# Hybrid block on one core: spreading the running sums of the scan by a picking column over rows of three rounded parts

### What does this kernel compute?

```python
a = (dt * a_coef).reshape(b, nc, q, SSD_GROUPS, SSD_REP).transpose(0, 1, 3, 4, 2)
a_cum = jnp.cumsum(a, axis=-1)
...
causal = jnp.tril(jnp.ones((q, q), dtype=bool))
lmat = jnp.exp(jnp.where(causal, a_cum[..., :, None] - a_cum[..., None, :], -jnp.inf))
cb = jnp.einsum('bclgn,bcsgn->bcgls', cc, bc)
y_diag = jnp.einsum('bcgrls,bcsgrp->bclgrp', cb[:, :, :, None] * lmat, xdt)
```

### What was edited?

The running sums of a chunk, three copies of the 32 heads side by side, are turned once by four products into rows (head on the partition, token along the row) in PSUM bank 7. VectorE rounds them into three parts of the rounded type on 96 partitions, RT: the sum, the rest, and the rest of that. PICK holds one column per head, with ones in the three partitions of that head. A product of PICK's column, broadcast as the weights, with RT then spreads the running sums of a head in both directions, 256 columns. A bank now holds both directions of two heads in place of one direction of four, and lowered, exps and decayed follow that order.

```diff
--- before.py
+++ after.py
@@ -234,6 +234,8 @@
         DEC = take(12, SH)
         NAC = take(4, SH)
         SW = at(cond_at, 6, SH)
+        RT = take_r("sum_rows", 2, 2, P)
+        PICK = take_r("pick", SH)
         assert place["at"] <= arena_n
         CBM = RSTD.rearrange("p (a b c) -> p a b c", a=2, b=2)
         S = HT.rearrange("p a b -> p (a b)")[:, 0:2048].rearrange("p (a b) -> p a b", a=4)
@@ -297,6 +299,7 @@
         acum_ready, cbm_ready, xd_ready, ys_ready = (sem(n) for n in ("acum_ready", "cbm_ready", "xd_ready", "ys_ready"))
         dt_exp_in, dt_exp, a_ready, dec_raw, dec_ready, sw_ready = (
             sem(n) for n in ("dt_exp_in", "dt_exp", "a_ready", "dec_raw", "dec_ready", "sw_ready"))
+        rows_raw, rows_ready = sem("rows_raw"), sem("rows_ready")
         z_done, conv_done, xbc_silu, xtr_ready, xtr_done = (
             sem(n) for n in ("z_done", "conv_done", "xbc_silu", "xtr_ready", "xtr_done"))
         xw_ready, st_ready, s0_done, s1_done, cb_ready = (
@@ -731,6 +734,15 @@
                                          start=n == 0, stop=n == len(terms) - 1)
                 last.then_inc(dec_raw, 1)
 
+            def sum_rows():
+
+                pe.wait_ge(acum_ready, 1)
+                for col in range(4):
+                    d, c = divmod(col, 2)
+                    last = pe.matmul(psum[0:3 * SH, 7, (2 * c + d) * P:(2 * c + d + 1) * P],
+                                     YO[:, 2, 3 * SH * col:3 * SH * (col + 1)], ident, start=True, stop=True)
+                last.then_inc(rows_raw, 1)
+
             def to_tokens(tile):
 
                 pe.wait_ge(xbc_silu, tile + 1)
@@ -746,6 +758,8 @@
                 project(U_XBC + i, i % 2, (2 * (i % 2), 2 * (i % 2) + 1), T if i < 10 else L, free)
                 if i == 1:
                     decay_sums()
+                if i == 3:
+                    sum_rows()
                 for tile in (2 * i - 2, 2 * i - 1):
                     if 0 <= tile < 20:
                         to_tokens(tile)
@@ -759,14 +773,14 @@
 
                 g, u = divmod(v, 4)
                 c, half = divmod(u, 2)
-                for d in range(2):
-                    n = 2 * v + d
+                for q in range(2):
+                    n = 2 * v + q
                     if n >= 2:
                         pe.wait_ge(mm_ready, n - 1)
-                    for h in range(4):
-                        head = REP * g + 4 * half + h
-                        last = pe.matmul(psum[:, 5 + d, h * P:(h + 1) * P],
-                                         ACUM[:, 2 * d + c, head:head + 1].broadcast_to([P, P]), ident,
+                    for h in range(2):
+                        head = REP * g + 4 * half + 2 * q + h
+                        last = pe.matmul(psum[:, 5 + q, :].rearrange("p (d h l) -> p d h l", d=2, h=2)[:, :, h, :],
+                                         PICK[0:3 * SH, head:head + 1].broadcast_to([3 * SH, P]), RT[0:3 * SH, c, :, :],
                                          start=True, stop=True)
                     last.then_inc(seg_ready, 1)
 
@@ -842,6 +856,7 @@
                 last.then_inc(grb_ready, 1)
 
             pe.wait_ge(sw_ready, 1)
+            pe.wait_ge(rows_ready, 1)
             seg(0)
             state_sums(0, range(4))
             chunk_products(0)
@@ -1237,12 +1252,13 @@
 
                 g, u = divmod(v, 4)
                 c, half = divmod(u, 2)
-                for d in range(2):
-                    act.wait_ge(min_ready, 2 * v + d + 1)
-                    for h in range(4):
-                        head = REP * g + 4 * half + h
-                        view = psum[:, 5 + d, h * P:(h + 1) * P]
-                        last = act.activation(view, view, ACT.Exp, bias=NAC[:, 2 * d + c, head:head + 1])
+                for q in range(2):
+                    act.wait_ge(min_ready, 2 * v + q + 1)
+                    for d in range(2):
+                        for h in range(2):
+                            head = REP * g + 4 * half + 2 * q + h
+                            view = psum[:, 5 + q, (2 * d + h) * P:(2 * d + h + 1) * P]
+                            last = act.activation(view, view, ACT.Exp, bias=NAC[:, 2 * d + c, head:head + 1])
                     last.then_inc(ex_ready, 1)
 
             def states_out(g):
@@ -1746,6 +1762,8 @@
             st.inc(dve.tensor_copy(DEC[:, 0:4, :], ACUM[:, 0:4, :]))
             st.inc(dve.tensor_scalar(NAC, ACUM[:, 0:4, :], -1.0, None, ALU.mult))
             st.inc(dve.tensor_copy(DEC[:, 6:8, :], ACUM[:, 4:6, :]))
+            st.inc(dve.tensor_copy(YO[:, 2, 0:12 * SH].rearrange("p (a r h) -> p a r h", a=4, r=3),
+                                   ACUM[:, 0:4, :].unsqueeze(2).broadcast_to([P, 4, 3, SH])))
             for n, (total, own) in enumerate(((4, 0), (5, 3), (10, 6), (10, 7), (11, 8), (11, 9))):
                 last = dve.tensor_tensor(DEC[:, (4, 5, 8, 9, 10, 11)[n], :], ACUM[:, total, :], ACUM[:, own, :], ALU.subtract)
                 if n < 5:
@@ -1760,7 +1778,22 @@
                 if n < 5:
                     st.inc(last)
             last.then_inc(sw_ready, 1)
-            for tile in range(7, 24):
+            for tile in range(7, 10):
+                conv_tile(tile)
+            dve.wait_ge(rows_raw, 1)
+            picked = YO[0:3 * SH, 1, 0:SH]
+            rest = YO[:, 0, :]
+            st.inc(dve.tensor_tensor(picked, ident[0:3 * SH, 0:SH], ident[0:3 * SH, SH:2 * SH], ALU.add))
+            rows = RT[:].rearrange("p c d l -> p (c d l)")
+            st.step(dve.tensor_copy(rows[0:3 * SH], psum[0:3 * SH, 7, :]))
+            st.inc(dve.tensor_tensor(PICK[0:3 * SH], picked, ident[0:3 * SH, 2 * SH:3 * SH], ALU.add))
+            st.step(dve.tensor_tensor(rest[0:3 * SH], psum[0:3 * SH, 7, :], rows[0:3 * SH].bitcast(F32), ALU.subtract))
+            st.inc(dve.tensor_copy(rows[SH:2 * SH], rest[SH:2 * SH]))
+            st.step(dve.tensor_copy(rows[2 * SH:3 * SH], rest[2 * SH:3 * SH]))
+            st.step(dve.tensor_tensor(rest[2 * SH:3 * SH], rest[2 * SH:3 * SH], rows[2 * SH:3 * SH].bitcast(F32),
+                                      ALU.subtract))
+            dve.tensor_copy(rows[2 * SH:3 * SH], rest[2 * SH:3 * SH]).then_inc(rows_ready, 1)
+            for tile in range(10, 24):
                 conv_tile(tile)
 
             heads = lambda ap: ap.rearrange("p (h d) -> p h d", d=SPD)
@@ -1792,11 +1825,12 @@
 
                 g, u = divmod(v, 4)
                 c, half = divmod(u, 2)
-                for d in range(2):
-                    dve.wait_ge(seg_ready, 2 * v + d + 1)
-                    view = psum[:, 5 + d, :].rearrange("p (h l) -> p h l", h=4)
-                    own = ACUM[:, 2 * d + c, REP * g + 4 * half:REP * g + 4 * half + 4]
-                    dve.tensor_tensor(view, view, own.unsqueeze(2).broadcast_to([P, 4, P]), ALU.min)\
+                for q in range(2):
+                    dve.wait_ge(seg_ready, 2 * v + q + 1)
+                    view = psum[:, 5 + q, :].rearrange("p (d h l) -> p d h l", d=2, h=2)
+                    head = REP * g + 4 * half + 2 * q
+                    own = ACUM[:, c:4:2, head:head + 2]
+                    dve.tensor_tensor(view, view, own.unsqueeze(3).broadcast_to([P, 2, 2, P]), ALU.min)\
                        .then_inc(min_ready, 1)
 
             def decayed(v):
@@ -1805,11 +1839,11 @@
                     dve.wait_ge(yd_ready, v - 1)
                 if v % 4 == 0:
                     dve.wait_ge(cbm_ready, v // 2 + 2)
-                for d in range(2):
-                    dve.wait_ge(ex_ready, 2 * v + d + 1)
-                    dve.tensor_tensor(MM[:, v % 2, d, :].rearrange("p (h l) -> p h l", h=4),
-                                      psum[:, 5 + d, :].rearrange("p (h l) -> p h l", h=4),
-                                      CBM[:, v % 4 // 2, d, :].unsqueeze(1).broadcast_to([P, 4, P]), ALU.mult)\
+                for q in range(2):
+                    dve.wait_ge(ex_ready, 2 * v + q + 1)
+                    dve.tensor_tensor(MM[:, v % 2, :, 2 * q * P:(2 * q + 2) * P].rearrange("p d (h l) -> p d h l", h=2),
+                                      psum[:, 5 + q, :].rearrange("p (d h l) -> p d h l", d=2, h=2),
+                                      CBM[:, v % 4 // 2, :, :].unsqueeze(2).broadcast_to([P, 2, 2, P]), ALU.mult)\
                        .then_inc(mm_ready, 1)
 
             def off_scaled(g, c):
```

### What does the profiler show before the change?

How to read it: one execution, slowest core, us unless ns; L and a number is a source line. 1 busy time by engine, 2 the same in 40 slices (tenths; PEclk the granted TensorE clock), 3 DMA queues, 4 the chain that set the end, 5 groups by cost and what they waited for, 6 DMA issues and landing times.

```text
span 2139.1 us, 26278 instructions
## 1 busy us (share of the span) xinstructions
PE 2034.1 (95%) x10068; PEld 1676.1 (78%) x10068; DVE 1504.5 (70%) x1520; ACT 1113.2 (52%) x1107; POOL 95.7 (4%) x133
## 2 busy tenths in 40 slices
PE   5999999999897999788899999999999999999997
PEld 3877778888786988667797888888888888888886
DVE  4767557643455355655548889898988989798985
ACT  3343242222123424434337777777777767777774
POOL 0000001000110000143000000000000000000000
PEclk9999989999998889999989999999999999999998
DMA  9422326532563422300057999999999999999992
GB/s 336 149 88 97 130 79 196 186 98 88 197 224 122 155 66 79 117 2 1 20 198 272 377 358 367 339 358 367 359 365 337 364 369 364 347 350 366 364 366 96
DMA packets 245246, 487.47 MB, mean 228 GB/s; under 512 B 9104, under 2 KB 86032, under 8 KB 245008
## 3 DMA queue, kind: packets, MB, share of 16 engines
q1 hardware_dynamic: 233616, 443.97, 58.4%
q0 software_dynamic: 11520, 41.95, 5.7%
HBM read 484.84 MB, written 1.05 MB: 227 GB/s over the span
## 4 chain that ended last, share of the span: by engine, by line
PE 89%; DVE 5%; ACT 4%; issue 2%; DMA 1%; SPq 0%; DVEq 0%; ACTq 0%
PE psum L476 26%; PE psum L477 25%; PE psum L478 25%; PE psum L768 1%; PE psum L955 1%; PE psum L455 1%; PE psum L623 1%; PE psum L781 1%; PE psum L636 1%; ACT psum L1245 1%; ACT dense_hi L1092 1%; PE psum L925 1%; ACT buffer L1077 1%; DMA buffer<-xT 1%; PE psum L939 1%
## 5 line engine op out<-in xcount | busy, mean ns | idle before, releaser
L1980 DVE TENSOR_TENSOR weight_lo<-buffer,weight_hi 128x2048 fp32r<-128x2048 f32 x336 | 767.9, 2290 | 116.1 <-ACT weight_hi L1322 115.0
L1322 ACT ACTIVATE weight_hi<-buffer 128x2048 fp32r<-128x2048 f32 x336 | 644.3, 1920 | 250.3 <-PE psum L478 250.3
L1454 DVE TENSOR_TENSOR dense_lo<-buffer,dense_hi 128x2048 fp32r<-128x2048 f32 x76 | 174.9, 2301 | 274.7 <-ACT dense_hi L1092 273.9
L476 PE MATMUL psum<-weight_hi,slots_hi 128*128 128x512 f32 x896 | 354.5, 396 | 1.8 <-issue 1.1
L478 PE MATMUL psum<-weight_hi,slots_lo 128*128 128x512 f32 x896 | 349.6, 390 | 0.0
L477 PE MATMUL psum<-weight_lo,slots_hi 128*128 128x512 f32 x896 | 348.8, 389 | 0.0
L476 PE MATMUL psum<-h_hi,dense_hi 128*128 128x512 f32 (+1 forms) x808 | 308.7, 382 | 20.2 <-DVE h_lo L1426 18.1
L477 PE MATMUL psum<-h_lo,dense_hi 128*128 128x512 f32 (+1 forms) x808 | 306.4, 379 | 0.0
L478 PE MATMUL psum<-h_hi,dense_lo 128*128 128x512 f32 (+1 forms) x808 | 304.7, 377 | 0.0
L1092 ACT ACTIVATE dense_hi<-buffer 128x2048 fp32r<-128x2048 f32 x76 | 145.3, 1911 | 282.5 <-PE psum L478 282.5
L476 PEld LDWEIGHTS psum<-h_hi,dense_hi 128*128 128x128 f32 x808 | 156.1, 193 | 55.0 <-issue 21.0
(11 more groups left out here) (261 smaller groups left out, 2418.0 us busy)
## 6 DMA issues: line engine op xcount, KB each, us to landing
buffer<-moe_w_gate SPq DMA_DIRECT2D x112, 1024.0 KB, 7.0
buffer<-moe_w_up SPq DMA_DIRECT2D x112, 1024.0 KB, 7.2
buffer<-moe_w_down SPq DMA_DIRECT2D x112, 1024.0 KB, 7.2
buffer<-ada_rows POOLq DMA_DIRECT2D x80, 512.0 KB, 4.7
buffer<-ssd_w_in SPq DMA_DIRECT2D x20, 1024.0 KB, 5.2
buffer<-ffn_w_gate SPq DMA_DIRECT2D x11, 1024.0 KB, 5.5
buffer<-ffn_w_up SPq DMA_DIRECT2D x11, 1024.0 KB, 5.2
buffer<-ab_w_in SPq DMA_DIRECT2D x9, 1024.0 KB, 5.3
```

Of the source, the lines that this page charges most:

```text
L476: pe.matmul(dst, wh, xh, start=start, stop=False)
L1322: act.activation(WH[u % PAIRS][:], raw[u % RAWS], ACT.Copy).then_inc(m_hi, 1)
L1454: dve.tensor_tensor(DWL[r][:].rearrange(flat), DRAW[r], DWH[r][:].rearrange(flat).bitcast(F32), ALU.subtract).then_inc(lo_done, 1)
L1980: dve.tensor_tensor(WL[u % PAIRS][:], raw[u % RAWS], WH[u % PAIRS][:].bitcast(F32), ALU.subtract)\
```

### What were the times without the change?

| | us |
|---|---|
| time, median of 3 | 2139.92 (2138.03 to 2142.17) |
| the profiled execution's own time | 2140.92 |
| its span | 2139.1 |
| its mean granted TensorE clock | 0.966 |

### What happened to the run time?

Change in run time: -0.58%.

| | before | after |
|---|---|---|
| time, median of 5 runs each, us | 2140.39 (2138.03 to 2142.17) | 2128.73 (2122.87 to 2130.92) |
| ratio, 95% interval | | 0.9942 (0.9926 to 0.9959) |
| span of the profiled execution, us | 2139.1 | 2126.9 |
| its mean granted clock | 0.966 | 0.960 |
| scan, first spreading product to first product of the output projection, us | 907.3 to 1052.7: 145.4 | 906.0 to 1037.6: 131.6 |

The account below looks back on a forecast made before the run. The prediction took TensorE to be busy most of the scan but not always last; 2139.9 - 15 (scan) + 1 (projections) gave about 2126 us, range 2116 to 2136 us in 8 of 10 cases.

Parts of the forecast that it names:

- 7.5 us forecast: Scan's spreading products: 64 rounded products of 256 columns keep about 27% of 27.8 us; at most 20 us leave the chain.
- Three quarters of 20 us will show.: Scan: of at most 20 us leaving the chain, three quarters, 15 us, were counted as gain.
- The first products, 3.75 us, hide part of the POOL work for the state sums; half of the gain there.: Scan's first spreading products: 3.75 us that hide part of POOL's state-sum work, so half of the gain there was expected.
- TensorE waiting more lets its clock fall more often.: Scan: a TensorE that waits more has its clock fall more often; no size of its own, within the three quarters.
- The chain passes through VectorE and ScalarE late in each group, which take over.: Scan, late in each group: instructions of unchanged size, eight exponentials at 2.14 us among them, take over once TensorE is early.
- One microsecond for turning the sums, VectorE's eight operations hidden.: Projections: four transposing products add 0.9 us on TensorE; eight VectorE operations, some 4 us, fit in VectorE's waits.
- VectorE may pay 40% more in the new layout: Scan: 0.28 us more on each of 64 VectorE operations, 18 us, gain half lost to waits: 2149 us; slower 0.04.

Follow-up runs that it names:

- the preparation alone: The kernel before plus turned sums, rounded rows and picking columns that nothing reads, with old spreading products and bank order: 2140.89 us against 2141.06 us, ratio 0.9999.

### Why was the prediction right, and where its steps missed?

Forecast were 2126 us and a gain of 14 us; measured were 2128.7 us, 11.7 us less than before. The main cause is the one forecast: the products that spread the running sums took 27.8 us of the scan's chain of waits and take 7.2 us now (7.5 us forecast), and the scan went from 145.4 to 131.6 us. With the new order of the banks alone, on the old products, the kernel took 2140.7 us and the scan 145.4 us, so the gain comes from the products. With one rounded product of 128 columns for each old one they took 14.1 us, so about two thirds of the 20.6 us came with the rounded type and one third with taking both directions in one product.

- "Three quarters of 20 us will show." Two thirds did: 13.8 of 20.6 us. The term was 1.2 us too large. That a guessed share came so near is in part luck, as its first reason failed and the clock had no price of its own.
- "The first products, 3.75 us, hide part of the POOL work for the state sums; half of the gain there." The reason was wrong, and the gain there was nil. POOL had ended the six inputs of the state sums by 907.7 us. The products fell from 3.75 to 1.20 us, and the state sums behind them rose from 5.15 to 7.58 us, since TensorE leaves a wait of 6.6 us at half its clock and stays there until about 912 us. Before, the full clock was back 3.6 us after the first product, after the change 6.0 us; why was not tried. With idle products in that wait and in the one behind the state sums, these pieces took 0.70 and 5.15 us, and the scan 5.0 us less. The Trainium skill says on the page "TensorE: Matmul & The Clock Gate", under "What's actually happening", that the half rate is the default state and that activity releases it. This case's trace agrees here, with 0.50 from 906 to 912 us and 1.00 behind it; but with products of 128 columns TensorE was busy from 995 to 1008 us without a pause, and its clock stayed at 0.50.
- "TensorE waiting more lets its clock fall more often." The clock was lower, 0.86 of the full one in the scan where it was 0.92, but not in this way: TensorE waited 1.1 us more (15.4 and 16.5 us), there were seven stretches at half the clock where there had been six, and they were longer, about 37 us in all where they had been 23 (estimates from the clock and length of the scan). The other products of the scan had 53.8 us of the chain before and have 62.4 us now. How these 8.6 us divide into half clock and newly exposed work was measured only for the two stretches at the start.
- "The chain passes through VectorE and ScalarE late in each group, which take over." In part: VectorE's minimum and product went from 10.5 to 14.7 us of the chain, the exponentials from 15.2 to 12.9 us. TensorE still counts most: with every new product done twice its share rose by 7.1 us and the scan by 4.4 us.
- "One microsecond for turning the sums, VectorE's eight operations hidden." From the first transposes of the projections to the scan 1.1 us were added, and 1.0 us in a kernel with the preparation alone (the whole took 2140.9 us against 2141.1, so the times don't show it). The turning is 0.9 us of it. VectorE's operations weren't quite hidden: the transposes of the next unit waited 0.43 us for ScalarE, which waited for the late convolution. The two-deep buffers cover the weights and the banks, but not this line of convolution, SiLU and transpose.
- "VectorE may pay 40% more in the new layout", the way to end slower. It didn't: the minimum takes 692 ns where it took 696, the product 682 where it took 681.
- Left out of the sum: 2.9 us were lost behind the scan in unchanged code, 2.4 us were won ahead of the projections. Both are no larger than the scatter of those parts: over the seven kernels traced, where they are the same, the part behind the scan took 1086.3 to 1089.9 us, and the projections' first transposes began at 784.5 to 789.2 us.

### What carries over to other kernels?

Where small products are on the chain of waits, count them: 128 rounded products of 128 columns cost as much here as 128 of 256 columns, so below 256 columns halving their number was worth more than shortening them. Look at the type first: the old products ran as two matmuls each, and the rounded type alone halved their time on the chain (27.8 to 14.1 us). Turning the operand once and picking from it cut 256 matmuls (128 products) to 64 at a cost of about 1 us. Before counting time removed from TensorE as gained, look at the clock of the stretch: what is taken out right behind a long wait can be given back by the work that takes its place at the half rate, as the 2.55 us here were (2.43 us given back).

### What did the runs show of the hardware?

- A product on the rounded type with 128 columns costs as much as one with 256: 128 of either had 14.1 and 14.3 us of the chain of waits. The weight load is the same for both. The Trainium skill, page "TensorE: Matmul & The Clock Gate", section "LDWEIGHTS (loading the stationary operand)", says that a load takes its time by the columns of the weights and not by the partitions; the trace agrees for the two kinds of spreading products, with a median of 188 ns for loads of 96 x 128 and 190 ns for 128 x 128; the columns aren't all, as the loads of 128 x 128 for the transposes in the projections had 141 ns. That the load is what bounds the narrow product was not tried.
- A busy TensorE can stay at half its clock: with products of 128 columns it was busy from 995 to 1008 us, all 13 us of them, at 0.50. After the wait ahead of the scan the full clock came back 3.6 us after the first product before the change and 6.0 us after it. What in the work sets this was not shown. The scan's clock was 0.88 with 128 products of 256 columns and 0.83 with 128 of 128 columns, in one execution of each, while the medians of the two kernels lie 0.3 us apart.
- Work whose result nobody reads can shorten a stage: 50 idle products in two waits of TensorE took 5.0 us off the scan. Over the whole kernel it was 2.1 us, with intervals that overlap.
